# Where a projection group stands beside the turn of the attention probabilities, and when VectorE splits them

## The chip, the cores and the metric

The kernel runs on one core of a Trainium2 chip. The metric is device microseconds of one execution. The core has five engines that run their own instruction streams and wait for each other by semaphores: TensorE (PE, with its weight loads as PEld), VectorE (DVE), ScalarE (ACT), GpSimd (POOL) and SyncE (SP, which here only issues DMAs). Every stream is executed in the order in which it is written: an instruction that waits holds up all that stand behind it on its engine.

## What is computed

One hybrid encoder layer over 1280 tokens (two sequences, 256 and 1024 long), width 1024. The change touches its windowed attention, 16 heads in 4 groups, blocks of 128 queries that see their own block of keys and one on each side:

```
def block_fn(args):
    j, qj, kj, vj = args
    kpos = j * BLOCK - BLOCK + jnp.arange(3 * BLOCK)
    valid = in_window & ((kpos >= 0) & (kpos < S))[None, :]
    s = jnp.einsum('bqgrd,bkgd->bgrqk', qj, kj) * scale + alibi
    s = jnp.where(valid, s, -jnp.inf)
    p = jax.nn.softmax(jnp.concatenate([s, sink_col], axis=-1), axis=-1)[..., :-1]
    return jnp.einsum('bgrqk,bkgd->bqgrd', p, vj)
```

The layer runs this beside a bidirectional mLSTM branch with the same number of head groups; both read projections of the normed input, are gated and merged, and a gated FFN with a convolution follows.

## The kernel before

All engine streams are written out by hand, one function per engine, and the order of the calls in each function is the order on the chip. Float32 products are made of three fast ones: every operand is split into a high part and the rest (`_h`, `_l`), and a dense product (`dense`, lines 1637 to 1639) issues high by high, low by high and high by low for each of eight contraction tiles, 24 matmuls for one group of up to 512 columns. GpSimd splits the weights of a unit into `ring_h` and `ring_l` (lines 669 and 672) as soon as the last group that uses the slot is done.

There are four head groups. For each, the mLSTM stage runs first (`mlstm`), then the attention stage (`attend`). The first three heads are one loop of three passes, and in their attention stages TensorE also computes the projections M of the next head, 22 groups in fixed order: groups 0 to 11 (three chunks of 512, 512 and 256 tokens for each of four units; `unit_group`) and groups 12 to 21 (`vo_group`, lines 1670 to 1672, 512 columns each). Group g writes PSUM bank g % 2 and first waits, in `bank_free`, until group g - 2 has been evicted from that bank. ScalarE evicts groups 0 to 11 (`evac`, line 895), VectorE groups 12 to 21 (`evac_vo`, lines 1208 and 1209). The last head has no next head; there TensorE runs two groups of the mLSTM branch product (`branch_m`) in each block from 1 on, and VectorE multiplies them by the gates (`gate_product`, line 1363).

The ten query blocks j of an attention stage go through a pipeline of three engines. Blocks 0, 1, 2 and 9 see two blocks of keys, the others three:

- TensorE: `a_turn(j)` waits for the normalised probabilities (`a_p`) and transposes them into banks 6, 7 and 5 (line 1832), and inside it `a_scores(j + 1)` (line 1813) makes the next block's scores in banks 2 to 4. Then two groups from the table `M_BESIDE[j]`, which is `[2j + 4, 2j + 5]` up to block 7, `[20]` for block 8 and `[21]` for block 9. Then `a_values(j)` (lines 1845 and 1846), which waits for the low parts of the turned probabilities (`a_pl`).
- VectorE, in one pass of its loop over j: `scores_max(j + 1)` (lines 1325 and 1328) and `exp_bias(j + 1)` (1333, 1336, 1338); `split_probs(j)` (1390), one subtraction for each block of keys; `split_query(j + 2)` (1379); the eviction of the first of the block's groups if it is one of VectorE's; `normalise(j + 1)` (1345, 1347, 1350); the eviction of the second; `add_out(j)` (1396).
- ScalarE, in one pass: `evac_pt(j)` (1030), which copies the turned probabilities as high parts; `split_query(j + 2)` (1046); `exps(j + 1)` (1022, 1024), which waits for `exp_bias(j + 1)`; then the evictions of the block's groups that are ScalarE's; `evac_o(j)` (1054).

ScalarE's loop, which the change leaves as it is, reads in its middle:

```
if j + 1 < NB:
    exps(j + 1, h)
if not dense and j == 0:
    ym_hi(2, 3, 4)
for g in M_BESIDE[j]:
    if dense and g < 12:
        evac_m(g, h, 1)
evac_o(j, h)
```

Of the kernel before, what the change touches and what calls it, by code (L numbers as in the profile page):

```python
# [66 lines left out]
M_BESIDE = [[2 * j + 4, 2 * j + 5] for j in range(NB - 2)] + [[20], [21]]  # L67
# [78 lines left out]
def lin(f, h):  # L146

    if isinstance(h, int):
        return f(h)
    a, b = f(0), f(1)  # L150
    assert f(2) == 2 * b - a
    return h * (b - a) + a if b != a else a


def build(nc, w, xt, cols, bvo, sink, outs):
# [259 lines left out]
    def kblocks(j):  # L415
        lo, hi = seq_of(j)
        return list(range(max(lo, j - 1), min(hi, j + 2)))
# [5 lines left out]
    def tiles_before(j):  # L423

        return sum(len(kblocks(n)) for n in range(j))
# [19 lines left out]
    with ctx_block as block:  # L445
# [668 lines left out]
        def _(dve):  # L1114
# [201 lines left out]
            def scores_max(j, h):  # L1316

                kb = kblocks(j)
                a, b = (kb[0] - j + 1) * P, (kb[-1] - j + 2) * P
                dve.wait_ge(a_s_done, lin(lambda k: NB * k + j + 1, h))  # L1320
                flat = ps[:, 2:5, :].rearrange("p b t -> p (b t)")
                if j > 0:
                    dve.wait_ge(a_t, lin(lambda k: NB * k + j, h))
                for r in range(QPG):
                    V.scalar_tensor_tensor(prob[:, r, a:b], absrel[:, a:b], slope8[:, bass.ds(h * QPG + r, 1)],  # L1325
                                           flat[:, S_AT[r] + a:S_AT[r] + b], ALU.mult, ALU.add)
                dve.drain()
                V.tensor_reduce(small[:, 16:20], prob[:, :, a:b], AX.X, ALU.max)  # L1328

            def exp_bias(j, h):  # L1330
                dve.drain()

                V.scalar_tensor_tensor(small[:, 16:20], sinks[:, bass.ds(h * QPG, QPG)], HD ** 0.5, small[:, 16:20],
                                       ALU.mult, ALU.max)
                dve.drain()
                V.tensor_scalar(small[:, 20:24], small[:, 16:20], -(HD ** -0.5), None, ALU.mult)
                dve.drain()
                V.tensor_tensor(small[:, 28:32], sinks[:, bass.ds(h * QPG, QPG)], small[:, 20:24],
                                ALU.add).then_inc(a_m, 1)
# [25 lines left out]
            def split_values(h):  # L1365
                dve.wait_ge(a_avt, lin(lambda k: k + 1, h))
                for n, blocks in enumerate((6, NB - 6)):
                    src = ps[:, 5 + n, 0:blocks * HD].rearrange("p (c e) -> p c e", c=blocks)
                    V.tensor_scalar(v_hl[n][:, :, 0], src, 1.0, None, ALU.mult)
                    dve.drain()  # L1370
                    last = V.tensor_tensor(v_hl[n][:, :, 1], src, v_hl[n][:, :, 0].bitcast(F32), ALU.subtract)
                last.then_inc(a_av, 1)

            def split_query(j, h):

                dve.wait_ge(a_qh, lin(lambda k: NB * k + j + 1, h))
                for odd in range(2):
                    rows, other = slice(HD * odd, HD * odd + HD), slice(HD - HD * odd, P - HD * odd)
                    last = V.tensor_tensor(q_st[j > 0][other, odd], aq_t[rows, :, j * P:(j + 1) * P],
                                           q_st[j > 0][rows, odd].bitcast(F32), ALU.subtract)  # L1380
                last.then_inc(a_ql, 1)

            def split_probs(j, h):

                if j == 0:
                    for s in range(2):
                        dve.wait_ge(s_gs[s], lin(lambda k: 16 * 6 * (k + 1), h))
                for n in range(len(kblocks(j))):
                    dve.wait_ge(a_pt, lin(lambda k: tiles_before(NB) * k + tiles_before(j) + n + 1, h))
                    last = V.tensor_tensor(prob_l[:, n], ps[:, TURN_BANK[n], :], prob_h[:, n].bitcast(F32),  # L1390
                                           ALU.subtract)
                last.then_inc(a_pl, 1)
# [6 lines left out]
            def attend(h, dense):  # L1399
                dve.drain()  # L1400
                split_values(h)
                dve.wait_ge(a_kh, lin(lambda k: k + 1, h))
                V.tensor_tensor(kk_l[:], kk_t[:], kk_h[:].bitcast(F32), ALU.subtract).then_inc(a_kl, 1)
                split_query(0, h)
                dve.wait_ge(m_y, lin(lambda k: 5 * (k + 1), h))
                scores_max(0, h)
                exp_bias(0, h)
                split_query(1, h)
                normalise(0, h)
                for j in range(NB):  # L1410

                    if j + 1 < NB:
                        scores_max(j + 1, h)
                        exp_bias(j + 1, h)
                    split_probs(j, h)
                    if j + 2 < NB:
                        split_query(j + 2, h)
                    vo = [g - 12 for g in M_BESIDE[j] if dense and g >= 12]
                    for blk in vo[:1]:
                        evac_vo(blk, h, 1)  # L1420
                    if not dense and j == 1:
                        for k in range(KT - 2, KT):
                            dve.wait_ge(b_hi, k + 1)
                            V.tensor_tensor(yl[:, k], ym_raw[:, k], yh[:, k].bitcast(F32), ALU.subtract  # L1424
                                            ).then_inc(b_mlod, 1)
                    if j + 1 < NB:
                        normalise(j + 1, h)
                    for blk in vo[1:]:
                        evac_vo(blk, h, 1)
                    if not dense and j >= 1:  # L1430
                        gate_product(2 * j - 2)
                        gate_product(2 * j - 1)
                    add_out(j, h)
                if dense:
                    pick_rows(h + 1)
                if not dense:
                    for n in range(2 * NB - 2, 3 * KT):
                        gate_product(n)

                dve.wait_ge(s_ya, lin(lambda k: 16 * NB * (k + 1), h))  # L1440

                dve.wait_ge(m_ye, lin(lambda k: 5 * (k + 1), h))
# [182 lines left out]
        def _(pe):  # L1625
# [49 lines left out]
            def m_dense(g, h, shift=0):  # L1675
                if g < 12:
                    unit_group("M", g // 3, g % 3, h, shift)
                else:
                    vo_group(g - 12, h, shift)
# [138 lines left out]
            def a_turn(j, h):  # L1818


                pe.wait_ge(a_p, lin(lambda k: NB * k + j + 1, h))
                if j == 0:
                    pe.wait_ge(a_av, lin(lambda k: k + 1, h))
                kb = kblocks(j)
                for n, blk in enumerate(kb):
                    o = (blk - j + 1) * P
                    if n == 2:
                        if j + 1 < NB:
                            a_scores(j + 1, h)
                        pe.wait_ge(a_o, lin(lambda k: NB * k + j, h))  # L1830
                    for r in range(QPG):
                        ins = nc.tensor.transpose(ps[:, TURN_BANK[n], r * P:(r + 1) * P], prob[:, r, o:o + P], ident[:])  # L1832
                ins.then_inc(a_t, 1)
                if len(kb) < 3 and j + 1 < NB:
                    a_scores(j + 1, h)
# [33 lines left out]
            def attend(h, is_dense):  # L1869
                if is_dense:  # L1870
                    m_dense(1, h, 1)
                pe.wait_ge(m_ye, lin(lambda k: 5 * (k + 1), h))
                a_scores(0, h)
                if is_dense:
                    for g in M_FIRST:
                        m_dense(g, h, 1)
                for j in range(NB):
                    a_turn(j, h)
                    if is_dense:
                        for g in M_BESIDE[j]:  # L1880
                            m_dense(g, h, 1)
                    elif j >= 1:
                        branch_m(2 * j - 2)
                        branch_m(2 * j - 1)
                    a_values(j, h)
                if not is_dense:
                    for n in range(2 * NB - 2, 3 * KT):
                        branch_m(n)
                pe.wait_ge(a_o, lin(lambda k: NB * (k + 1), h))
# [199 lines left out]
```

## Time and profile before

| what | value |
| --- | --- |
| three timed runs | 2833.08, 2833.33 and 2834.4 us, median 2833.33 |
| profiled execution, first to last instruction | span 2828.1 us |
| what lies around the span (median less span) | 5.2 us |
| TensorE busy | 2598.7 us, 92% of the span |
| VectorE, ScalarE, GpSimd busy | 63%, 22%, 37% |
| mean granted TensorE clock | 0.961 of full speed |

No time of the profiled execution is given beside its span; the runs agree within 0.05%, so its own time is taken as the median, 5.2 us above its span. The attention stages of the three looped heads lie at about 371 to 526, 707 to 864 and 1044 to 1202 us of the span, that of the last head at 1373 to 1556 us. A busy TensorE is one with a matmul in flight; the clock that was granted to it stands apart from that, as a share of full speed, and 0.50 is the lower of its two levels (1.2 of 2.4 GHz).

### The profile page before, as it was taken

Reading aid. Unit: us, or ns where it says so; the run is one execution under the profiler, and the core shown is the slowest. Engines: PE = TensorE matmul, PEld = TensorE weight load, DVE = VectorE, ACT = ScalarE, POOL = GpSimd, SP = SyncE. Lnnn points to the kernel's source line nnn. Section 1 sums busy time; section 2 is a strip of 40 time slices with the busy share of each in tenths; the row PEclk is TensorE's granted clock in tenths of the full one; section 3 lists DMA queues with packets and bytes.
Section 4 is the critical chain, followed back from the end, with each engine's and each line's share of the span. In section 5 each row is a group of like instructions: output and inputs, shape, how many; then the busy total and the mean of one; then the engine's idle time right before and its main releaser. Section 6 shows DMA issues by size and latency. Waiting matters only on the chain.

```text
span 2828.1 us, 40134 instructions
## 1 busy us (share of the span) xinstructions
PE 2598.7 (92%) x15036; PEld 2372.0 (84%) x15036; DVE 1794.3 (63%) x2582; ACT 635.4 (22%) x1445; POOL 1051.1 (37%) x490
## 2 busy tenths in 40 slices
PE   7799999999899989999588899898999999999996
PEld 4688778787787877788477799898999999999996
DVE  5537766687667766677767564878875126876312
ACT  4101343223431233313422101231210111111001
POOL 4511220213202221021412235565566665666663
PEclk9899999999999999999789999999999999999998
DMA  3101210112111211112242443231323233232321
GB/s 111 59 30 55 81 41 27 41 52 85 29 32 40 74 64 31 28 47 72 103 140 80 146 130 117 90 112 67 122 86 112 101 102 141 74 111 74 112 83 60
DMA packets 106845, 223.51 MB, mean 79 GB/s; under 512 B 9720, under 2 KB 52232, under 8 KB 106688
## 3 DMA queue, kind: packets, MB, share of 16 engines
q1 hardware_dynamic: 78016, 203.08, 21.0%
q10 hardware_dynamic: 28672, 18.36, 2.5%
q8 instruction: 96, 1.57, 0.2%
q14 instruction: 61, 0.50, 0.1%
HBM read 173.91 MB, written 47.42 MB: 78 GB/s over the span
## 4 chain that ended last, share of the span: by engine, by line
PE 72%; DVE 15%; DVEq 4%; ACT 3%; issue 3%; DMA 1%; ACTq 0%; POOL 0%; POOLq 0%; SPq 0%
PE ps L1637 18%; PE ps L1639 18%; PE ps L1638 18%; PE ps L1813 3%; PE ps L1670 2%; PE ps L1672 2%; PE ps L1671 2%; PE ps L1832 2%; DVE prob L1350 2%; DVEq L1293 1%; PE ps L1735 1%; DVE o_ld L1292 1%; PE ps L1750 1%; DVE small L1328 1%; DVE prob L1325 1%
## 5 line engine op out<-in xcount | busy, mean ns | idle before, releaser
L669 POOL TENSOR_TENSOR ring_h<-raw,colt 128x1024 fp32r<-128x1024 f32 x229 | 444.9, 1943 | 1665.3 <-PE ps L1639 948.3
L672 POOL TENSOR_TENSOR ring_l<-raw,ring_h 128x1024 fp32r<-128x1024 f32 x229 | 565.5, 2469 | 32.5
L1637 PE MATMUL ps<-ht_h,ring_h 128*128 128x512 f32 (+3 forms) x1464 | 536.1, 366 | 26.9 <-DVE ht_l L1424 9.3
L1638 PE MATMUL ps<-ht_l,ring_h 128*128 128x512 f32 (+3 forms) x1464 | 521.7, 356 | 0.0
L1639 PE MATMUL ps<-ht_h,ring_l 128*128 128x512 f32 (+3 forms) x1464 | 521.3, 356 | 0.0
L1637 PE MATMUL ps<-h_h,ring_h 128*128 128x320 f32 (+1 forms) x1408 | 440.4, 313 | 19.6 <-DVE f_z L1550 11.5
L1638 PE MATMUL ps<-h_l,ring_h 128*128 128x320 f32 (+1 forms) x1408 | 439.4, 312 | 0.0
L1639 PE MATMUL ps<-h_h,ring_l 128*128 128x320 f32 (+1 forms) x1408 | 439.2, 312 | 0.0
L1637 PEld LDWEIGHTS ps<-ht_h,ring_h 128*128 128x128 f32 x1464 | 278.6, 190 | 67.0 <-DVE ht_l L1424 10.2
L1486 DVE TENSOR_TENSOR acc<-acc,sq 128x322 f32<-128x322 f32 (+1 forms) x84 | 113.5, 1351 | 312.1 <-ACT sq L740 310.3
L1639 PEld LDWEIGHTS ps<-ht_h,ring_l 128*128 128x128 f32 x1464 | 277.9, 190 | 35.9
L1638 PEld LDWEIGHTS ps<-ht_l,ring_h 128*128 128x128 f32 x1464 | 278.8, 190 | 33.0 <-issue 0.2
L1637 PEld LDWEIGHTS ps<-h_h,ring_h 128*128 128x128 f32 x1408 | 267.9, 190 | 20.9 <-issue 9.3
L1639 PEld LDWEIGHTS ps<-h_h,ring_l 128*128 128x128 f32 x1408 | 268.3, 191 | 0.0
L1638 PEld LDWEIGHTS ps<-h_l,ring_h 128*128 128x128 f32 x1408 | 267.7, 190 | 0.2
L1670 PE MATMUL ps<-ring_h,ht_h 128*128 128x512 f32 x320 | 127.9, 400 | 18.8 <-POOL ring_l L672 18.8
L1325 DVE SCALAR_TENSOR_TENSOR prob<-absrel,slope,ps 128x384 f32<-128x384 f32 (+1 forms) x160 | 79.0, 556 | 97.7 <-PE ps L1832 63.0
L1638 PE MATMUL ps<-f_z,ring_h 128*128 128x320 f32 x448 | 138.4, 309 | 0.0
L1639 PE MATMUL ps<-f_z,ring_l 128*128 128x320 f32 x448 | 138.4, 309 | 0.0
L1637 PE MATMUL ps<-f_z,ring_h 128*128 128x320 f32 x448 | 138.4, 309 | 0.0
L1227 DVE RECIPROCAL g_st<-g_st 128x512 f32<-128x512 f32 (+1 forms) x48 | 135.4, 2820 | 3.5
L1534 DVE TENSOR_SCALAR cv<-a_s,colt 128x256 f32<-128x256 f32 (+1 forms) x66 | 78.8, 1221 | 84.4 <-ACT a_s L811 84.1
(231 smaller groups left out, 4680.1 us busy)
## 6 DMA issues: line engine op xcount, KB each, us to landing
raw<-w SPq DMA_DIRECT2D x229, 512.0 KB, 3.3
gate_scratch<-g_st SPq DMA_DIRECT2D x32, 256.0 KB, 2.0
xr<-xt SPq DMA_DIRECT2D x2, 2568.0 KB, 9.7
x_scratch<-x SPq DMA_DIRECT2D x2, 2568.0 KB, 8.6
zo_scratch<-o_st SPq DMA_DIRECT2D x40, 128.0 KB, 1.7
o_ld<-zo_scratch ACTq DMA_DIRECT2D x40, 128.0 KB, 2.1
ym_scratch<-y_st ACTq DMA_DIRECT2D x40, 128.0 KB, 1.9
ya_scratch<-ya_st ACTq DMA_DIRECT2D x40, 128.0 KB, 2.5
```

The lines of the kernel that those rows point to most:

```text
L669: nc.gpsimd.tensor_tensor(ring_h[:, :, slot * P:(slot + 1) * P], raw[:, rslot], one_col.unsqueeze(2).to_broadcast([P, KT, P]), ALU.mult)
L672: nc.gpsimd.tensor_tensor(ring_l[:, :, slot * P:(slot + 1) * P], raw[:, rslot], ring_h[:, :, slot * P:(slot + 1) * P].bitcast(F32), ALU.su ...
L1227: V.reciprocal(st, st).then_inc(s_g1, 1)
L1325: V.scalar_tensor_tensor(prob[:, r, a:b], absrel[:, a:b], slope8[:, bass.ds(h * QPG + r, 1)], flat[:, S_AT[r] + a:S_AT[r] + b], ALU.mult, ...
L1350: last = V.tensor_scalar(prob[:, r, a:b], prob[:, r, a:b], small[:, 36 + r:37 + r], None, ALU.mult)
L1486: V.tensor_tensor(acc[st][:, a:b], acc[st][:, a:b], sq[st][:, j % slots, 0:b - a], ALU.add)
L1534: V.tensor_scalar(cv[:, a:b], a_s[:, o + 1:o + 1 + b - a], col(1), col(3), ALU.mult, ALU.add)
L1637: mm(out_ap, wh, hi(k + k_first), start=first and k == 0, stop=False)
L1638: mm(out_ap, wh, lo(k + k_first), start=False, stop=False)
L1639: ins = mm(out_ap, wl, hi(k + k_first), start=False, stop=last and k == kts - 1)
L1670: mm(ps[:, g % 2, :], ht_h[:, k, t], ring_h[:, k, :], start=k == 0, stop=False)
L1813: ins = mm(ps[:, 2 + lo // 512, lo % 512:lo % 512 + hi - lo], q_st[j > 0][:, r % 2, r // 2], keys[:, k0:k0 + hi - lo], start=n == 0, stop= ...
```

## The change

In the attention stages of the three looped heads, TensorE runs the first of a block's groups ahead of `a_turn(j)` instead of behind it; the second stays behind it. Blocks 8 and 9 have one group, which now stands ahead, so that nothing is left between their turn and `a_values`. In all four heads VectorE runs `split_probs(j)` ahead of `scores_max(j + 1)` instead of behind `exp_bias(j + 1)`. Nothing is added or removed, and no DMA, no tile and no ScalarE instruction moves.

```
                 for j in range(NB):
 
+                    split_probs(j, h)
                     if j + 1 < NB:
                         scores_max(j + 1, h)
                         exp_bias(j + 1, h)
-                    split_probs(j, h)
                     if j + 2 < NB:
                         split_query(j + 2, h)
...
                 for j in range(NB):
+                    if is_dense:
+                        m_dense(M_BESIDE[j][0], h, 1)
                     a_turn(j, h)
                     if is_dense:
-                        for g in M_BESIDE[j]:
+                        for g in M_BESIDE[j][1:]:
                             m_dense(g, h, 1)
```

TensorE before, at the end of block 5 of a looped head; the first two rows are the last two products of `a_values(5)`, and what an instruction waits for stands behind it (`a_probs` is set by `normalise`):

```order
L1845 MATMUL ps<-prob_h,v_hl_b 128x512
L1846 MATMUL ps<-prob_l,v_hl_b 128x512
L1832 MATMUL ps<-ident,prob 128x128 [waits a_probs]
L1832 MATMUL ps<-ident,prob 128x128 x7
L1813 MATMUL ps<-kk_h,q_st 128x384 [waits a_query_lo,a_max]
L1813 MATMUL ps<-kk_l,q_st 128x384
```

The same place now:

```order
L1845 MATMUL ps<-prob_h,v_hl_b 128x512
L1846 MATMUL ps<-prob_l,v_hl_b 128x512
L410 REGISTER_ALU
L1670 MATMUL ps<-ring_h,ht_h 128x512 [waits dense_evac_dve]
L1671 MATMUL ps<-ring_l,ht_h 128x512
L1672 MATMUL ps<-ring_h,ht_l 128x512
```

Behind block 5's values TensorE now comes to group 16, whose first matmul waits for an eviction by VectorE (`dense_evac_dve`, that of group 14), and only behind its 24 matmuls to the turn of block 6.

VectorE before, in the pass j = 5 of a looped head:

```order
L1396 TENSOR_TENSOR ya_st<-ya_st,ps 64x512 [waits a_out_lo_part]
L1325 SCALAR_TENSOR_TENSOR prob<-absrel,slope_73,ps 128x384 [waits a_probs_transposed,a_scores]
L1325 SCALAR_TENSOR_TENSOR prob<-absrel,slope_73,ps 128x384 x3
L1328 TENSOR_REDUCE small<-prob 128x4
L1333 SCALAR_TENSOR_TENSOR small<-sinks,small 128x4
L1336 TENSOR_SCALAR small<-small 128x4
L1338 TENSOR_TENSOR small<-sinks,small 128x4
L1389 REGISTER_ALU
L1390 TENSOR_TENSOR prob_l<-ps,prob_h 128x512 [waits a_probs_hi]
```

The same pass now, from the last of its three splits on:

```order
L1389 REGISTER_ALU
L1390 TENSOR_TENSOR prob_l<-ps,prob_h 128x512 [waits a_probs_hi]
L1325 SCALAR_TENSOR_TENSOR prob<-absrel,slope_73,ps 128x384 [waits a_probs_transposed,a_scores]
L1325 SCALAR_TENSOR_TENSOR prob<-absrel,slope_73,ps 128x384 x3
L1328 TENSOR_REDUCE small<-prob 128x4
L1333 SCALAR_TENSOR_TENSOR small<-sinks,small 128x4
L1336 TENSOR_SCALAR small<-small 128x4
L1338 TENSOR_TENSOR small<-sinks,small 128x4
```

The three splits, each of which waits for a copy by ScalarE (`a_probs_hi`), now stand ahead of the biased scores, their maximum and the bias of the exponent; what followed the splits before (the query split, the eviction, `normalise`) follows the bias directly.

## Rows read from the trace of the kernel before

**Rows 1.** Page, the chain that ended last: shares of the span by engine.

```profile
PE 72%; DVE 15%; DVEq 4%; ACT 3%; issue 3%; DMA 1%; ACTq 0%; POOL 0%; POOLq 0%; SPq 0%
```

**Rows 2.** Waits of PE, 371 to 526 us: us in total, times, longest us.

```profile
PE ps L1832 <- DVE prob L1350: 9.8, 4, 4.0
PE ps L1845 <- DVE prob_l L1390: 0.5, 2, 0.3
```

**Rows 3.** Timeline of PE, head 0, blocks 5 and 6: start, us, instruction.

```profile
462.87 0.48 PE L1670 MATMUL ps<-ring_h,ht_h 128*128 128x512 f32 x1
...
473.88 0.39 PE L1845 MATMUL ps<-prob_h,v_hl_a 128*128 128x512 f32 x1
...
475.27 0.93 PE L1832 MATMUL ps<-ident,prob 128*128 128x128 f32 x7
```

**Rows 4.** Timeline of DVE, the same stretch; [idle before it, and what ended that].

```profile
463.22 2.19 DVE L1325 SCALAR_TENSOR_TENSOR prob<-absrel,slope,ps 128x384 f32<-128x384 f32 x4 [1.69 <-PE ps L1832]
...
467.92 1.89 DVE L1390 TENSOR_TENSOR prob_l<-ps,prob_h 128x512 fp32r<-128x512 f32 x3
469.84 0.86 DVE L1379 TENSOR_TENSOR q_st<-aq_t,q_st 64x256 fp32r<-64x256 f32 x2
...
471.06 0.41 DVE L1209 TENSOR_TENSOR o_st<-ps,bias_vo 128x256 f32<-128x256 f32 x1
```

**Rows 5.** Timeline of ACT, the same stretch.

```profile
463.65 1.08 ACT L1030 ACTIVATE prob_h<-ps 128x512 fp32r<-128x512 f32 x2
...
468.01 0.62 ACT L1022 ACTIVATE prob<-prob,small 128x384 f32<-128x384 f32 x1 [2.57 <-DVE small L1338]
...
470.42 0.19 ACT L1024 ACTIVATE small<-small 128x4 f32<-128x4 f32 x1
```

**Rows 6.** Timelines of PE, DVE and ACT, head 0, block 0.

```profile
391.83 0.28 PE L1637 MATMUL ps<-ht_h,ring_h 128*128 128x256 f32 x1
...
394.71 0.39 PE L1845 MATMUL ps<-prob_h,v_hl_a 128*128 128x512 f32 x1
...
386.59 1.66 DVE L1325 SCALAR_TENSOR_TENSOR prob<-absrel,slope,ps 128x256 f32<-128x256 f32 x4 [2.34 <-PE ps L1813]
...
385.44 1.09 ACT L1030 ACTIVATE prob_h<-ps 128x512 fp32r<-128x512 f32 x2 [2.28 <-PE ps L1832]
...
390.30 0.51 ACT L1022 ACTIVATE prob<-prob,small 128x256 f32<-128x256 f32 x1 [2.87 <-DVE small L1338]
...
392.39 0.67 ACT L895 ACTIVATE mq_t<-ps,hc 128x512 f32<-128x512 f32 x1
```

**Rows 7.** Timelines of POOL and DVE, head 0: a weight split, and DVE beside it.

```profile
415.06 1.90 POOL L669 TENSOR_TENSOR ring_h<-raw,colt 128x1024 fp32r<-128x1024 f32 x1 [15.67 <-PE ps L1639]
417.10 2.38 POOL L672 TENSOR_TENSOR ring_l<-raw,ring_h 128x1024 fp32r<-128x1024 f32 x1
...
417.30 2.21 DVE L1338 TENSOR_TENSOR small<-sinks,small 128x4 f32<-128x4 f32 x1
```

**Rows 8.** Timeline of PE, head 0: the turns of blocks 0, 3 and 4.

```profile
384.31 1.09 PE L1832 MATMUL ps<-ident,prob 128*128 128x128 f32 x8 [2.99 <-DVE prob L1350]
...
424.13 1.97 PE L1832 MATMUL ps<-ident,prob 128*128 128x128 f32 x8 [2.18 <-DVE prob L1350]
...
442.40 1.97 PE L1832 MATMUL ps<-ident,prob 128*128 128x128 f32 x8 [4.00 <-DVE prob L1350]
```

**Rows 9.** Windows: us, busy PE, PEld, DVE, ACT, POOL, then PEclk, DMA share, GB/s.

```profile
424.00:426.00 2.00, 1.86 (x9) 1.87 (x10) 0.67 (x2) 0.00 (x0) 0.00 (x0) 0.50 0.03 8
...
442.00:444.00 2.00, 1.60 (x8) 1.60 (x9) 0.94 (x3) 0.00 (x0) 0.00 (x0) 0.50 0.64 203
444.00:446.00 2.00, 2.00 (x10) 2.00 (x9) 0.00 (x0) 0.00 (x0) 0.00 (x0) 0.50 0.15 59
446.00:448.00 2.00, 2.00 (x12) 1.86 (x11) 0.00 (x0) 0.04 (x1) 0.00 (x0) 0.63 0.00 0
```

**Rows 10.** Waits of PE, last head, 1373 to 1556 us.

```profile
PE ps L1832 <- DVE prob L1350: 24.8, 7, 10.4
```

More of the change, by code:

```diff
@@ L1410, in attend @@
                 for j in range(NB):
+                    split_probs(j, h)
                     if j + 1 < NB:
@@ L1414, in attend @@
                         exp_bias(j + 1, h)
-                    split_probs(j, h)
                     if j + 2 < NB:
@@ L1877, in attend @@
                 for j in range(NB):
+                    if is_dense:
+                        m_dense(M_BESIDE[j][0], h, 1)
                     a_turn(j, h)
                     if is_dense:
-                        for g in M_BESIDE[j]:
+                        for g in M_BESIDE[j][1:]:
                             m_dense(g, h, 1)
```

## The prediction

> **What bounds the kernel now.** I read the chain of waits first: TensorE holds 72% of it, VectorE 15% [rows 1], so an edit counts where TensorE waits. Then the waits of TensorE in one attention stage of a looped head: 9.8 us in 4 waits of the turn for `normalise`, and 0.5 us for the split probabilities [rows 2]. The other two looped heads show the same sums. So 10.3 of some 155 us a head is idle there; the rest is matmul work, which the change doesn't alter. Last the timelines of three engines over one block [rows 3 to 5], to see what stands between one turn and the next.
>
> In block 5 the turn is done at 462.87, where the first of two groups begins; 11.01 us later, at 473.88, the values begin, so a group of 512 columns takes 5.5 us; the values take 1.39 us, and the next turn comes at 475.27 [rows 3]. VectorE's chain is shorter than that and TensorE doesn't wait. The reader is to see that what hides this chain is two groups that find their PSUM banks free: they stand behind the turn, the turn waits for `normalise`, and by then the bank's last user has been evicted.
>
> **The change part by part.** *A group ahead of the turn, regular step (groups 14, 16, 18, 20).* The group needs the bank of the group two before it, which VectorE evicts in the pass of that earlier group, behind the biased scores, the bias and the query split. So the group is not free to fill the gap before the turn: it waits for a part of the same chain. Now VectorE begins with the three splits. The first copy by ScalarE is done when the other two begin, at 463.65 [rows 5]; from some 463.75 three splits take 1.89 [rows 4], to 465.65. The scores begin there and not at 463.22, 2.45 later. From their start to the end of the bias is 467.92 - 463.22 = 4.70, which gives 470.4. Query split and eviction take 471.06 + 0.41 - 469.84 = 1.63 [rows 4], so the bank is free at 472.0. TensorE is through with its second group and the values at 462.87 + 5.5 + 1.39 = 469.8. It waits 2.3 us, and `normalise` is ready within the group that follows. Four such steps: 9.2 us a head.
>
> *Groups 6, 8, 10 and 12.* Here ScalarE evicts, behind the exponentials of the next block. Exponentials and eviction take 392.39 + 0.67 - 390.30 = 2.76 us for two blocks of keys [rows 6], and 470.42 + 0.19 - 468.01 + 0.67 = 3.27 for three [rows 5].
>
> Group 6: the two copies are done at 385.44 + 1.09 = 386.5 [rows 6], two splits (0.63 each, a third of 1.89) end at about 387.3, so the scores begin 0.7 later than 386.59. From scores to exponentials is 390.30 - 386.59 = 3.71, which gives 391.0. But group 5 has 256 columns, 394.71 - 391.83 = 2.88 us [rows 6], and is now done at about 386.4 + 2.9 = 389.3. GpSimd then splits the next unit's weights for 417.10 + 2.38 - 415.06 = 4.4 us, to 393.7. A small operation of VectorE that falls into such a split takes 2.21 us, until the split ends [rows 7]; three of them fall into this one. I take the bias to end with the split, 393.7. The eviction ends at 396.5; TensorE, with two pairs of values (0.9), is free at 390.2. It waits 6.3 us; if nothing collided, 3.6.
>
> Groups 8 and 10, in the same way: after the scores VectorE begins 0.9 and 0.4 us later (the splits are hidden by the scores but for that). Group 8: 0.9 + 3.71 + 2.76 = 7.4 against 5.5 + 0.9 = 6.4, a wait of 1.0. Group 10: 0.4 + 4.70 + 3.1 (a short eviction) = 8.2 against 6.4, a wait of 1.8.
>
> Group 12: from the end of block 3's turn, the scores at 0.35 + 2.45 = 2.8, the bias at 7.5, held by the weight split behind group 11 (2.9 to 7.4) to some 7.9, then 3.27: 11.2. TensorE has group 11 (2.88) and the values (1.39), 4.3. It waits 6.9 us.
>
> *The ends of the stage.* Block 0's turn gets a group ahead of it, and its 2.99 us [rows 8] go. Blocks 8 and 9 have nothing left between turn and values: the values wait for copy and split, 2.8 us (as above, 465.65 - 462.87) and about 2.1 with two blocks of keys. Block 9's turn waits some 0.5.
>
> Sum: 9.2 + 6.3 + 1.0 + 1.8 + 6.9 + 2.8 + 2.1 + 0.5 = 30.6 us a head in place of 10.3: **+20 us a head**.
>
> *The clock.* After the waits of 2.18 and 4.00 us the eight transposes take 1.97 us, after the one of 2.99 us 1.09 [rows 8]; the granted clock behind the first two is 0.50, its lower level [rows 9]. Busy time by missing clock, the four windows lose 0.9, 0.8, 1.0 and 0.7, in all 3.4 us a head, some 4 with their edges. One wait costs between nothing (2.99 us) and 2.5 us (behind 4.00). The head will have two long waits, nearest to the 4.00: 2.5 each; and six of 1.8 to 2.8 us, nearest to the 2.18 and the 2.99, one of which cost about 1.4 with its edge and one nothing: 1.0 each. 11 in place of 4: **+7 us a head**.
>
> The Trainium skill (TensorE: Matmul & The Clock Gate, section A second HAM failure mode: psum-queue depth-cycling) tells of a kernel in which short idle times between groups of matmuls, from cycling through PSUM banks, made the clock fall and rise again and again. By it each of these waits would cost the clock, and the sum would be that of the second rival. The 2.99 us wait at full clock speaks against it.
>
> *VectorE's order in the last head.* TensorE's order there stays. `normalise` comes up to 2.45 us later in the six blocks with three blocks of keys. At two of them, beside two groups of 512 columns, the turn doesn't wait now; at the other four it does, and mostly because a small operation of VectorE waits for a weight split to end [rows 7], which ends no later for it. Between -2 (values that come earlier) and +10 (four times 2.45) I take **+2**, nearer to the lower end. All waits for the turn in that head are 24.8 us now [rows 10], most of it at blocks 0 and 1, where the splits hide behind the scores.
>
> No DMA and no ScalarE instruction moves. GpSimd's weight splits follow their groups as before; TensorE leaves GpSimd more time, not less.
>
> Total: 3 x (20 + 7) + 2 = +83 us. The profiled execution (2828.1 us span and 5.2 around it, taken as the median) becomes 2833 + 83 = **2916**.
>
> **The rivals.** *1. The bank is free in time, and the group does cover the gap.* It decides at the eviction: if that ended 2.3 us sooner in a regular step, no group would wait. Then only the ends are left, 5.4 us a head in place of 10.3, and about 2 us of clock come back: 3 x -7 + 2 = -19, **2814**. For it: ScalarE is idle for long stretches (2.57 and 2.87 us ahead of its exponentials [rows 5, 6]). Against it: those stretches are waits for VectorE, and the eviction stands behind them in ScalarE's stream.
>
> *2. The clock falls after every wait* of about 2 us: eight at 2.5 are 20 in place of 4: 3 x (20 + 16) + 6 = +114, **2947**. For it: two falls behind three waits [rows 8, 9].
>
> *3. The clock holds* as after the 2.99 us: 3 x (20 - 4) + 2 = +50, **2883**.
>
> *4. The edit only moves waits.* Were the eviction on time and the turn late instead, by the 2.45 us that VectorE loses, the kernel would stay near 2833: the groups' total is the same. The rows that speak against rival 1 speak against this.
>
> **How the numbers follow.** My forecast 0.65; rival 2 0.15; rival 3 0.13; rival 1 0.04; rival 4 0.01; slower in another way 0.02. The unknown collision of group 6 moves the sum by 3 x 2.7 = 8 us, the clock by +-30. The range, 2878 to 2948, takes in rivals 2 and 3 and leaves out the fast cases. About 0.2% (5.7 us) can be told from no change: faster 0.04, within 0.01, slower 0.95.
>
> **What would show it.** Right: in the looped heads the first matmul of groups 14 to 20 waits some 2.3 us for VectorE's eviction (L1209), that of groups 6 and 12 over 6 us for ScalarE's (L895); blocks with groups of 512 columns come every 17.5 us and not every 15.2; the values of blocks 8 and 9 wait over 2 us; the turn's waits nearly vanish there; a head's stage grows by some 27 us, of which the clock has 7. Wrong: no wait ahead of L1670, or a stage that grows by under 15 us.

## The result, and the profile after

The changed kernel takes 2897.15 us (median of four runs, 2893.49 to 2904.11) where the kernel before took 2833.86 beside it: a ratio of 1.0227, with an interval of 1.0209 to 1.0245, about +64 us. The profiled span grows by 2891.7 - 2828.1 = 63.6 us. The forecast was 2916, slower, and the time lies in the range. The places of the loss are the ones named; the sum is 19 us too high, and that lies with the clock.

Chain of waits of the kernel after:

```profile
PE 69%; DVE 16%; ACT 5%; DVEq 4%; issue 4%; DMA 1%; ACTq 0%; POOL 0%; POOLq 0%; SPq 0%
```

TensorE holds 69% of the chain and not 72% [rows 1]: what it lost stands with VectorE and ScalarE. Waits of TensorE after, attention stage of head 0, 371 to 560 us (engine, line and what it waited for: us in all, times, longest):

```profile
PE ps L1670 <- DVE o_st L1209: 8.3, 4, 2.1
PE ps L1670 <- ACT mk_t L895: 6.8, 1, 6.8
PE ps L1637 <- ACT mq_t L895: 6.4, 1, 6.4
...
PE ps L1845 <- DVE prob_l L1390: 4.6, 2, 2.6
PE ps L1637 <- ACT mk_t L895: 2.5, 2, 1.7
PE ps L1832 <- DVE prob L1350: 0.3, 1, 0.3
```

The 9.8 us of waits for the turn [rows 2] are down to 0.3, and in their place stand 8.3 + 6.8 + 6.4 + 2.5 = 24.0 us in eight waits of groups for an eviction, and 4.6 of the values of blocks 8 and 9. Together 29.0 in place of 10.3, +18.7; heads 1 and 2 show the same waits to within 0.02 us each. The same waits one by one, in the timeline of PE (start, us, instruction, [idle before it, and what ended that]):

```profile
397.98 0.79 PE L1637 MATMUL ps<-ht_h,ring_h 128*128 128x512 f32 x1 [6.39 <-ACT mq_t L895]
...
448.29 0.79 PE L1670 MATMUL ps<-ring_h,ht_h 128*128 128x512 f32 x1 [6.83 <-ACT mk_t L895]
...
456.15 1.03 PE L1832 MATMUL ps<-ident,prob 128*128 128x128 f32 x8
...
468.19 0.50 PE L1670 MATMUL ps<-ring_h,ht_h 128*128 128x512 f32 x1 [2.10 <-DVE o_st L1209]
...
473.76 1.03 PE L1832 MATMUL ps<-ident,prob 128*128 128x128 f32 x8
...
485.80 0.50 PE L1670 MATMUL ps<-ring_h,ht_h 128*128 128x512 f32 x1 [2.08 <-DVE o_st L1209]
...
492.99 1.03 PE L1832 MATMUL ps<-ident,prob 128*128 128x128 f32 x8
...
533.49 0.49 PE L1845 MATMUL ps<-prob_h,v_hl_b 128*128 128x512 f32 x1 [2.60 <-DVE prob_l L1390]
...
544.05 0.50 PE L1845 MATMUL ps<-prob_h,v_hl_b 128*128 128x512 f32 x1 [2.01 <-DVE prob_l L1390]
```

The first two are groups 6 and 12, then come groups 14 and 16; groups 18 and 20 wait 2.09 and 2.07. From turn to turn it is 473.76 - 456.15 = 17.6 us, and 492.99 - 473.76 = 19.2 where the clock falls on the way. The turn now finds its probabilities ready, because the group ahead of it came late.

Why group 14 comes late is to be read in VectorE's pass before it (timeline of DVE, head 0, block 4's pass):

```profile
459.92 1.89 DVE L1390 TENSOR_TENSOR prob_l<-ps,prob_h 128x512 fp32r<-128x512 f32 x3 [9.43 <-ACT prob_h L1030]
461.73 2.18 DVE L1325 SCALAR_TENSOR_TENSOR prob<-absrel,slope,ps 128x384 f32<-128x384 f32 x4
463.98 1.75 DVE L1328 TENSOR_REDUCE small<-prob 128x4 f32<-128x1536 f32 x1
465.81 0.16 DVE L1333 SCALAR_TENSOR_TENSOR small<-sinks,small 128x4 f32<-128x4 f32 x1
...
466.49 0.86 DVE L1379 TENSOR_TENSOR q_st<-aq_t,q_st 64x256 fp32r<-64x256 f32 x2
467.38 0.42 DVE L1208 TENSOR_TENSOR v_tok<-ps,bias_vo 128x256 f32<-128x256 f32 x1
467.72 0.41 DVE L1209 TENSOR_TENSOR o_st<-ps,bias_vo 128x256 f32<-128x256 f32 x1
```

The eviction that frees the bank is the last of this list. It needs only a group that ended before the turn at 456.15, and VectorE sat idle for 9.43 us ahead of the splits, but its stream puts the splits, the scores, the bias and the query split first. It ends at 468.13, and the group starts at 468.19.

For group 6 the eviction is ScalarE's, and a weight split of GpSimd lies across the chain (timelines of DVE, ACT and POOL, head 0, block 0):

```profile
388.52 1.65 DVE L1325 SCALAR_TENSOR_TENSOR prob<-absrel,slope,ps 128x256 f32<-128x256 f32 x4
...
391.54 1.13 DVE L1333 SCALAR_TENSOR_TENSOR small<-sinks,small 128x4 f32<-128x4 f32 x1
...
393.00 2.16 DVE L1338 TENSOR_TENSOR small<-sinks,small 128x4 f32<-128x4 f32 x1
...
395.19 0.51 ACT L1022 ACTIVATE prob<-prob,small 128x256 f32<-128x256 f32 x1 [6.50 <-DVE small L1338]
...
397.26 1.03 ACT L895 ACTIVATE mq_t<-ps,hc 128x512 f32<-128x512 f32 x2
...
390.76 1.89 POOL L669 TENSOR_TENSOR ring_h<-raw,colt 128x1024 fp32r<-128x1024 f32 x1 [11.39 <-PE ps L1639]
392.80 2.34 POOL L672 TENSOR_TENSOR ring_l<-raw,ring_h 128x1024 fp32r<-128x1024 f32 x1
```

The bias ends at 395.16, a moment after GpSimd's split at 395.14: two of its three operations on 128x4 elements took 1.13 and 2.16 us, where one takes 0.16 in the pass shown above, and each of the two ends within 0.02 us of the end of a GpSimd operation. The prediction had the bias at 393.7, counted from a turn that was done at 386.4; here the turn and the scores behind it are done at 387.64, so that its sum gives 394.9.

The clock is where the sum was off; a fall is a drop of the granted clock to its lower level. Windows of the kernel after, head 0 (us, busy PE, PEld, DVE, ACT, POOL with their instructions, then granted clock, DMA share, GB/s):

```profile
396.00:398.00 2.00, 0.02 (x1) 0.02 (x1) 0.50 (x4) 2.00 (x9) 0.00 (x0) 0.50 0.78 258
448.00:450.00 2.00, 1.71 (x4) 1.42 (x5) 1.60 (x6) 1.19 (x3) 0.00 (x0) 0.50 0.02 4
468.00:470.00 2.00, 1.81 (x8) 1.51 (x9) 0.86 (x5) 1.69 (x6) 0.00 (x0) 1.00 0.19 66
485.80:487.20 1.40, 1.40 (x6) 1.18 (x7) 0.34 (x2) 1.38 (x6) 0.00 (x0) 1.00 0.32 99
487.20:490.60 3.40, 3.40 (x10) 2.67 (x9) 2.66 (x7) 0.12 (x1) 0.00 (x0) 0.51 0.10 32
506.00:508.00 2.00, 2.00 (x10) 1.64 (x10) 1.85 (x7) 0.55 (x1) 0.00 (x0) 1.00 0.18 62
```

The lower level, 1.2 GHz, comes with the waits of groups 6 and 12, as forecast: from 396 to 398 us, where TensorE still waits, 0.50 is granted. Behind the four equal waits of some 2.1 us it comes once, at group 16, and there 1.4 us after the work has begun again; behind groups 14, 18 and 20 the clock stays at 2.4 GHz. A group of 512 columns without a fall runs from 468.19 to 473.76, in 5.57 us; the group behind the wait of 6.83 takes 456.15 - 448.29 = 7.86, the one behind 2.08 takes 492.99 - 485.80 = 7.19. Falls thus cost 2.3 and 1.6 us; group 6, measured the same way, lost 1.9.

Waits of PE in the last head after, 1434 to 1620 us:

```profile
PE ps L1832 <- DVE prob L1350: 34.9, 7, 10.4
```

There the turn waits 34.9 us in place of 24.8 [rows 10], and the values' waits, 7.2 us before, are gone. From the first scores to the end of attention this head takes some 4.2 us longer (1434.25 to 1618.10, against 1373.34 to 1553.04).

### The profile page after: what moved, and what is told of

Its sections match the earlier page's. It is cut to its first block, busy times and chain, and to the rows that moved or that the text cites. A ratio compares the mean times of both kernels' runs of the same rounds, so it can differ in the third digit from the quotient of the medians.

```text
span 2891.7 us, 40134 instructions
## 1 busy us (share of the span) xinstructions
PE 2609.0 (90%) x15036; PEld 2373.0 (82%) x15036; DVE 1765.7 (61%) x2582; ACT 633.8 (22%) x1445; POOL 1050.6 (36%) x490
## 4 chain that ended last, share of the span: by engine, by line
PE 69%; DVE 16%; ACT 5%; DVEq 4%; issue 4%; DMA 1%; ACTq 0%; POOL 0%; POOLq 0%; SPq 0%
PE ps L1637 18%; PE ps L1639 18%; PE ps L1638 18%; DVE prob L1325 2%; PE ps L1670 2%; DVE small L1328 2%; PE ps L1832 2%; PE ps L1813 2%; PE ps L1671 2%; PE ps L1672 2%; ACT prob L1022 1%; DVEq L1293 1%; PE ps L1735 1%; DVE o_ld L1292 1%; PE ps L1750 1%
## 5 line engine op out<-in xcount | busy, mean ns | idle before, releaser
L1637 PE MATMUL ps<-ht_h,ring_h 128*128 128x512 f32 (+3 forms) x1464 | 540.1, 369 | 51.9 <-ACT mq_t L895 19.2
L1390 DVE TENSOR_TENSOR prob_l<-ps,prob_h 128x512 fp32r<-128x512 f32 x104 | 65.9, 684 | 189.3 <-ACT prob_h L1030 189.3
```

The lines of the kernel that those rows point to most:

```text
L1637: mm(out_ap, wh, hi(k + k_first), start=first and k == 0, stop=False)
```

## The experiments

The theory of the prediction is theory 1 in what follows: a group ahead of the turn comes late because the eviction that frees its bank stands, in the stream of its engine, behind the chain that the group is to cover. The rivals explain the loss without the eviction: by VectorE's new order alone (theory 2), or by a cover that is smaller because only one group is left behind the turn (theory 3). The kernel before was timed anew beside the experiments: 2828.37 us beside VectorE's part, TensorE's part, both evictions ahead and one more group ahead, 2829.71 beside the others. Where times that were not taken beside each other are compared, it is by their ratios.

**VectorE's part alone.** TensorE's loop is that of before.

```
+split_probs(j, h)
 if j + 1 < NB:
     scores_max(j + 1, h)
     exp_bias(j + 1, h)
-split_probs(j, h)
```

> Only VectorE's part of the change: split_probs(j) ahead of scores_max(j + 1), TensorE's order as before. Theory 1 (the cost of the change is that a group put ahead of the turn waits for an eviction that stands behind the next block's scores): here no group stands ahead, so only the 2.45 us by which normalise comes later are paid, where the turn has no slack: some 3 us more waiting in a looped head, 4 in the last head, 2840 to 2852 us. Theory 2 (the splits ahead of the scores lengthen every block's chain, and that is the cost): most of the 63 us, 2880 or more. Theory 3 (one group behind the turn is too little cover for the values): as before or faster, 2834 or less.

Measured: 2843.01 us, ratio 1.0056 (1.004 to 1.0073), +15. In head 0 the turn waits for `normalise`, as before, and longer:

```profile
PE ps L1832 <- DVE prob L1350: 13.2, 4, 4.3
```

3 x (13.2 - 10.3) = 9 us, and 4.4 by which the last head's stage takes longer, make 13 of the 15. So the reordering of VectorE is a small loss by itself, where the whole change loses 64.

**TensorE's part alone.** VectorE's loop is that of before.

```
 for j in range(NB):
+    if is_dense:
+        m_dense(M_BESIDE[j][0], h, 1)
     a_turn(j, h)
     if is_dense:
-        for g in M_BESIDE[j]:
+        for g in M_BESIDE[j][1:]:
             m_dense(g, h, 1)
```

> Only TensorE's part of the change: the first group ahead of the turn, VectorE's order as before. Theory 1: the groups ahead wait as long in sum, but part of it earlier: with the split behind the scores, the values wait behind a single group (some 6 us in blocks 0, 3 and 8, 1.3 in blocks 4 to 7), and the bank is free by then: some 18 us more waiting in a looped head, 2880 to 2900. Theory 2: near the kernel before, under 2850. Theory 3: as slow as the whole change or slower, 2890 to 2910, with the waits at the values alone.

Measured: 2891.5 us, 1.0226 (1.0209 to 1.0243), +63. Waits of PE in head 0, as above:

```profile
PE ps L1845 <- DVE prob_l L1390: 25.5, 9, 6.3
...
PE ps L1637 <- ACT mk_t L895: 0.8, 2, 0.6
```

TensorE's half carries the loss. Theory 2 falls here. Yet the waits stand at the values, not at the groups: with VectorE's old order the splits come behind the scores and the bias, the values behind the turn have one group as cover, and are the latest. That is what a smaller cover gives too, so theories 1 and 3 are not told apart by this run; the next does it. The loss of this run is as large as that of the whole change, but it stands at another wait.

**The whole change, with the evictions ahead of the chain.** TensorE's order, and the number of groups behind the turn, are those of the change. ScalarE evicts the group that ran ahead of the turn right behind its copies, and VectorE at the start of its pass.

```
     evac_pt(j, h)
+    if dense and M_BESIDE[j][0] < 12:
+        evac_m(M_BESIDE[j][0], h, 1)
...
-    for g in M_BESIDE[j]:
+    for g in M_BESIDE[j][1:]:
...
+if dense and M_BESIDE[j][0] >= 12:
+    evac_vo(M_BESIDE[j][0] - 12, h, 1)
 split_probs(j, h)
...
```

> The whole change, and the group that stands ahead of the turn is evicted first: by ScalarE right behind evac_pt(j) instead of behind exps(j + 1), by VectorE at the start of its pass instead of behind the query split. Theory 1: the waits of groups 6 to 10 and 14 to 20 go; what stays is block 1's turn (2.7 us), group 12 behind the weight split (3.3) and the ends (5.5), 11.5 us a looped head in place of 29: 2832 to 2848. Theories 2 and 3: the splits still stand ahead and one group behind, so 2875 or more.

Measured: 2822.3 us (ten runs), 0.9977 (0.9968 to 0.9987): 6 us faster than before, and by the ratios (1.0227 less 0.9977) 71 faster than the change. Waits of PE in head 0 (the added lines shift the numbers by two):

```profile
PE ps L1847 <- DVE prob_l L1392: 4.6, 2, 2.6
PE ps L1672 <- POOL ring_l L672: 3.2, 1, 3.2
PE ps L1834 <- DVE prob L1352: 2.4, 2, 2.1
```

No group waits for an eviction any more; group 12 still waits 3.2 us, now for GpSimd's split of its weights, and the turn of block 1 waits 2.1. The blocks of `vo` groups come at the old pace (timeline of PE):

```profile
459.94 1.03 PE L1834 MATMUL ps<-ident,prob 128*128 128x128 f32 x8
...
475.21 1.03 PE L1834 MATMUL ps<-ident,prob 128*128 128x128 f32 x8
```

15.27 us from turn to turn, with the same one group behind each. Theories 2 and 3 fall; the place of the eviction decides. The expectation missed on the size: it was worked out from 2833, and the kernel before is at 2828.4 here, but against that too the run is some 5 us below the low end. Its waits, 10.2 us in head 0, are as long as before. The missing clock (busy time of TensorE times the share of full speed that was not granted, summed over windows of 0.5 us from a stage's first scores to its last values) is 9.1 us in the three looped heads together, where the kernel before has 16.7. These three stages take 8.1 us less in all, the last head's 3.9 more: some 4 of the 6 us. Whether evictions that are ahead would help with VectorE's old order too was not run.

**Only one of the two evictions ahead.** The edit above, cut to ScalarE's part, and then to VectorE's.

> The whole change, with only ScalarE's evictions of the group ahead moved up, behind evac_pt(j). Theory 1: the waits of groups 6, 8 and 10 (8.9 us a head) go and that of 12 falls from 6.8 to about 3.3, block 1's turn waits some 2.1 instead; VectorE's four waits of 2.1 stay: 10 us a head less than the whole change, ratio to the kernel before about 1.011. A rival, that the longer VectorE chain is what holds TensorE and the group's wait only stands in for it: ratio 1.02 or more.

> The whole change, with only VectorE's evictions of the group ahead moved up, to the start of its pass. Theory 1: the four waits of 2.1 go, 8.3 us a head, those for ScalarE (15.7) stay: ratio to the kernel before about 1.013. The rival of the run with ScalarE's evictions first: 1.02 or more.

Measured: 2863.58 us, 1.0119 (1.01 to 1.0138), and 2864.26 us, 1.0126 (1.0108 to 1.0144). Each takes away its own waits and leaves the others: with ScalarE's moved, the four waits of 2.1 us stay (first row, lines shifted by two); with VectorE's moved, those of 6.8 and 6.4 stay (second and third row):

```profile
PE ps L1672 <- DVE o_st L1211: 8.3, 4, 2.1
...
PE ps L1670 <- ACT mk_t L895: 6.8, 1, 6.8
PE ps L1637 <- ACT mq_t L895: 6.4, 1, 6.4
```

Against the repeat of the change below, timed beside them, the two are worth 34 and 33 us, together 67: nearly what both in one kernel give.

The run with ScalarE's part also bears on the clock. Its four waits of 2.07 to 2.10 us in head 0 end at 455.34, 474.60, 492.23 and 509.87, and the windows behind them read:

```profile
456.00:460.00 4.00, 4.00 (x12) 3.13 (x11) 3.00 (x9) 0.85 (x4) 0.00 (x0) 0.58 0.12 43
474.60:478.00 3.40, 3.40 (x15) 2.81 (x16) 2.31 (x8) 1.50 (x6) 0.00 (x0) 1.00 0.15 43
492.20:496.00 3.80, 3.77 (x16) 3.12 (x17) 2.68 (x9) 1.54 (x6) 0.00 (x0) 1.00 0.10 35
512.00:516.00 4.00, 4.00 (x14) 3.20 (x13) 1.95 (x6) 0.00 (x0) 0.00 (x0) 0.67 0.10 33
```

Here two of the four lose the clock, the first and the last, none of them the one that lost it in the whole change. Head 2 has the same two, head 1 the last alone.

**The whole change again.**

> The whole change once more, to see how far the falls of the clock repeat. If they hang on the waits alone, the profile shows the three falls a head of the first one, at group 6, at group 12 and at one of the four waits of 2.1 us; if also on when a wait comes, others of the waits of 2 to 3 us show one. Ratio 1.02 to 1.025 either way.

Measured: 2897.69 us, 1.0239 (1.0217 to 1.0261). In head 0 the waits are the same and the clock falls at the same three groups, 6, 12 and 16.

**One more group ahead of the loop instead.** VectorE's order and the two groups behind the turn are those of before; one group more runs before the first turn, and from then on each block takes the next two. At block 3, where the short group 11 would leave too little in front of the turn, it runs ahead of the turn and ScalarE evicts it right behind its copies.

```
-M_FIRST = [2, 3]
-M_BESIDE = [[2 * j + 4, 2 * j + 5] for j in range(NB - 2)] + [[20], [21]]
+M_FIRST = [2, 3, 4]
+M_AHEAD = [[], [], [], [11], [], [], [], [], [], []]
+M_BESIDE = [[5, 6], [7, 8], [9, 10], [12], [13, 14], [15, 16], [17, 18], [19], [20], [21]]
...
```

> VectorE's order as before; TensorE runs three groups ahead of block 0's turn instead of two (2, 3, 4), then 5 and 6, 7 and 8, 9 and 10 behind the turns of blocks 0 to 2, group 11 ahead of block 3's turn and 12 behind it, two each behind blocks 4 to 6, and one behind each of blocks 7, 8 and 9; ScalarE evicts group 11 right behind evac_pt(3). Theory 1 (cover is gained by a group whose bank has long been free): waits of 9 us a looped head, none over 2, in place of 10.3 with two over 2 at block 0 and 4, and fewer falls of the clock: 2808 to 2826. Theories 2 and 3 say nothing against the kernel before: 2830 to 2836.

Measured: 2815.41 us, 0.9949 (0.9931 to 0.9967): faster than both kernels, by 13 us than the one before and by the ratios 79 than the change. Waits of PE in head 0 (line numbers shifted by one to four):

```profile
PE ps L1836 <- DVE prob L1354: 5.7, 4, 1.8
...
PE ps L1849 <- DVE prob_l L1394: 1.8, 3, 1.3
PE ps L1674 <- POOL ring_l L673: 1.7, 1, 1.7
```

The waits sum to 9.2 us, hardly less than the 10.3 of before, but none is over 2 us. The three looped stages together take 446.7 us in place of 461.1: 3 x 1.1 of that are waits, and the missing clock, summed as above, is 3.4 us in place of 16.7 and so has most of the gain. What is left of it is one fall each in heads 0 and 1, about 1.7 us.

**The same, with the evictions of groups 3 and 4 right behind block 0's copies.** TensorE's order is that of the kernel above.

```
-M_FIRST = [2, 3, 4]
-M_AHEAD = [[], [], [], [11], [], [], [], [], [], []]
+M_FIRST = [2]
+M_AHEAD = [[3, 4], [], [], [11], [], [], [], [], [], []]
```

> The run with three groups ahead of block 0's turn, but ScalarE evicts groups 3 and 4 behind evac_pt(0) and not behind exps(0). TensorE's order is the same. Theory 1: group 5 then waits about 0.8 us for the eviction of group 3, and its weight split moves with it; sum of waits 7 us a head against 9: as fast as that run or up to 6 us faster, ratio 0.992 to 0.995.

Measured: 2810.98 us, 0.9941 (0.9922 to 0.996), with waits of 8.3 us in head 0. It is the fastest of all, but its interval and that of the kernel above overlap, so the two are not told apart.

## Why the prediction was right, and where it was off

- *What bounds the kernel, and the sign.* Right: the groups ahead of the turn wait for their bank. Shown by moving the evictions alone, which takes the loss away.
- *Groups 14, 16, 18 and 20.* 2.3 us each were forecast for VectorE's eviction, 2.07 to 2.10 measured; the period 17.5, measured 17.6.
- *Groups 6 and 12.* 6.3 and 6.9 forecast for ScalarE's, 6.39 and 6.83 measured; the collision with GpSimd's weight split was there for group 6, and for group 12 too, where one operation of the bias took 0.80 us. Groups 8 and 10: 1.0 and 1.8, measured 0.85 and 1.66.
- *The ends of the stage.* 2.8, 2.1 and 0.5, measured 2.60, 2.01 and 0.34. All the waits: 30.6 a head, measured 29.0; this term is +18.7 and not +20.
- *The clock.* This is the term that was mis-sized: +7 us a head, measured +2 in head 0 and nothing in heads 1 and 2. First, what the clock cost before was read in head 0 alone, where the wait of 2.99 us held it. The same wait in head 1 (and in head 2) is followed by the lower level (rows below this list). So the missing clock of the stages before is 4.0, 6.3 and 6.4 us and not 4 in each, and the step that took the 2.99 us wait for one at full clock does not hold. Second, "six of 1.8 to 2.8 us" at 1.0 each: by the prediction's own list there are seven such waits (four groups, group 10 and two values), and only one, at group 16, lost the clock within the stage, 1.6 us. The two long waits lost 1.9 and 2.3, not 2.5 each. The stages after miss 6.1, 6.2 and 6.3 us. In three heads this is some 2 us where 21 were forecast, as much as the 19 us by which the sum is too high.
- *The last head.* +2 forecast, +4.2 measured. The turn's waits grow by 10.1, of which 7.2 come back from the values; the missing clock of this stage, for which the term had nothing, goes from 14.1 to 17.6.
- *The tally.* A looped head's stage was to grow by some 27 us; the three grow by 22.4, 20.2 and 20.2. Of each, 18.7 are waits, the clock has 2.2 in head 0 and nothing in the others, and some 1.5 stand in TensorE's busy time and were not followed up. With the last head it is 66.9, and 3.3 us less between and around the stages give the 63.6 of the span. Apart from the clock the terms that were set too high (waits by 4 us, the stretches around the stages by 3) and too low (busy time by 5, the last head by 2) make up for each other, which is luck.

The turn of block 0 in head 1 of the kernel before, and windows behind it and behind the same turn of head 2 (granted clock 0.64 and 0.62):

```profile
719.71 1.21 PE L1832 MATMUL ps<-ident,prob 128*128 128x128 f32 x8 [2.99 <-DVE prob L1350]
...
720.00:722.00 2.00, 2.00 (x15) 2.00 (x14) 0.00 (x0) 1.05 (x2) 0.00 (x0) 0.64 0.00 0
1058.00:1060.00 2.00, 2.00 (x13) 2.00 (x12) 0.00 (x0) 1.08 (x2) 0.00 (x0) 0.62 0.00 0
```

Rival 1 (the bank is free in time) did not come about, but its point of decision was right: with the evictions moved its kernel exists, at -6 us where 2.3 us sooner was to give -19. Rival 2 is out: three of the waits of a head lose the clock within the stage, some 6 us and not 20. By the Trainium skill (TensorE: Matmul & The Clock Gate, section A second HAM failure mode: psum-queue depth-cycling) idle times from cycling through PSUM banks drop the clock again and again; this trace agrees for the waits of 6.39 and 6.83 us, and for one of four of 2.1. Rival 3 had no fall at all. Its 2883 lies 14 us from 2897, nearer than the forecast's 2916, but the falls stayed, so that is luck. With a clock that costs what it did before, the prediction's other terms give 3 x 20 + 2 = +62, or 2895. Rival 4 is out: the waits of a head are not moved but nearly three times as long.

## What to carry to other kernels

A group of work that is moved ahead of a wait covers it only if its buffer is free by then: follow the buffer's last reader back through its engine's stream, and if that reader stands behind the chain that is to be covered, the wait has only moved. So the eviction is moved together with the group, or work is put there whose bank has long been free. Look at the lengths of single waits and not only at their sum: with nearly the same idle time, a kernel without any wait over 2 us was 13 us faster, most of it by the clock; that the length alone makes this difference was not tested. And read a price in every stage that repeats: the same wait of 2.99 us cost no clock in the first head and 1.7 us in each of the next two.

## What was not expected of the hardware

Equal waits do not cost equal clock. Of the four waits of 2.07 to 2.10 us in a head, one was followed by the lower clock, at the same group in each of the three heads and again in the repeat; in the kernel with ScalarE's evictions moved it was two of the four, or one, and others. In the kernel before, the wait of 2.99 to 3.00 us ahead of the first turn kept the clock in head 0 and lost it in heads 1 and 2. At group 16 the fall came 1.4 us after work had begun again (485.80 and 487.20), in the waits of over 6 us it came within the wait. What selects the wait was not found: such a price can be bounded, here by 0 and 1.7 us for waits of 2 to 3 us, but not told for a single wait.
